# Splitting the first group's sums into steps, and working layer 0's second feed-forward product by seven block products for three of four tile pairs

## What was changed

The second product of layer 0 is worked by seven block products for the pairs of output tiles (0,4), (1,5) and (2,6); tiles 3 and 7 stay plain, in halves. A pair's seven products have 16 matmul calls of 256 columns each. VectorE makes four weight sums for each pair, into slots 1 and 2 of the ring, and hidden sums into one buffer that is rewritten; `first_block`, `lower_left`, `lower_right` and `upper_right` add the results to x. The pieces of the modulation are spread between them. The slots of the weights ring change. In `ffn_first` the sums of the first group are made one per step, at the steps in `ROWS_AT` and `SUMS_AT`, and in layer 0 the norm of the second half of the tokens moves into steps 0 and 1.

```diff
-    RING1_SLOT += [3, 0, 1] * 4
-    RING1 += [("f2", _l, b) for b in ((0, 1, 2, 3, 4, 5, 6, 7), (0, 4, 1, 5, 2, 6, 3, 7))[_l]]
-    RING1_SLOT += ([3, 0, 1, 2] * 2, [3, 0] * 4)[_l]
+    RING1_SLOT += ([3, 0, 1] * 4, [1, 3, 0] * 4)[_l]
+    RING1 += [("f2", _l, b) for b in (0, 4, 1, 5, 2, 6, 3, 7)]
+    RING1_SLOT += ([3, 0] * 4, [1, 3] * 4)[_l]
...
+        SUMS_AT, ROWS_AT = ((4, 5, 7, 8), (13, 14, 15)), ((10, 11, 13, 14), (6, 7, 9, 12))
+        PAIR_ORDER = ((1, 5, 4, 2, 6, 3, 7), (1, 7, 2, 6, 5, 4, 3), (1, 4, 2, 6, 5, 7))
+        F2A = {(p, k): 7 * p + i for p in range(3) for i, k in enumerate(PAIR_ORDER[p])}
+        F2A.update({(3, 3): 20, (3, 7): 21, (2, 3): 22, (4, 3): 23, (4, 7): 24})
+        F2A_BANK = [n % 6 for n in range(24)] + [2]
...
-                    if l == 1 and i == 0:
-                        root(5)
-                    if l == 1 and i == 1:
-                        scaled(5)
+                    if i == 0:
+                        root((2, 5)[l])
+                    if i == 1:
+                        scaled((2, 5)[l])
...
-            for q in (1, 2):
-                squares(q)
-                root(q)
-                scaled(q)
+            squares(1)
+            root(1)
+            scaled(1)
+            squares(2)
             ffn(0)
+            for p, k in ((0, 1), (0, 5), (1, 1), (1, 5), (2, 1), (2, 5)):
+                n = F2A[p, k]
+                act.wait_ge(sm["f2_ps"], n + 1)
+                if p:
+                    act.wait_ge(sm["x_done"], X_ORDER.index(("f2", 0, 11 + p if k == 5 else (8, 13)[p - 1])) + 1)
+                A(qa[k // 5], ps[:, F2A_BANK[n], 0:256], ACT.Copy).then_inc(sm["q_sb"], 1)
+            act.wait_ge(sm["x_done"], X_ORDER.index(("f2", 0, 6)) + 1)
...
-            mean_square(2)
-            normed(2)
...
-            def row_sums(l, g):
+            def row_sum(l, g, i):
                 s, value = ring1_landed(("g1", l, g))
-                dve.wait_ge(r1_in[s], value)
                 a11, a12, a21, a22 = (ring1[s][:, 1024 * i:1024 * i + 1024] for i in range(4))
                 n = WS_BASE[l] + 4 * g
-                if g:
-                    dve.wait_ge(sm["f1_ps"], F1_BASE[l] + 32 + 10 * g - 4)
-                V.tensor_tensor(h_s1, a21, a22, add).then_inc(sm["ws_ready"], 1)
-                V.tensor_tensor(a21, a11, a21, sub).then_inc(sm["ws_ready"], 1)
-                dve.wait_ge(sm["ws_ready"], n + 2)
-                V.tensor_tensor(a11, h_s1, a11, sub).then_inc(sm["ws_ready"], 1)
-                dve.wait_ge(sm["ws_ready"], n + 3)
-                V.tensor_tensor(a12, a12, a11, sub).then_inc(sm["ws_ready"], 1)
-
-            def first_sums(l):
-
-                n = T_BASE1[l]
+                dst, x, y, op = ((h_s1, a21, a22, add), (a21, a11, a21, sub), (a11, h_s1, a11, sub), (a12, a12, a11, sub))[i]
+                if i == 0:
+                    dve.wait_ge(r1_in[s], value)
+                    if g:
+                        dve.wait_ge(sm["f1_ps"], F1_BASE[l] + 32 + 10 * g - 4)
+                if i >= 2:
+                    dve.wait_ge(sm["ws_ready"], n + i)
+                V.tensor_tensor(dst, x, y, op).then_inc(sm["ws_ready"], 1)
+
+            def first_sum(l, i):
+
+                dst, x, y, op = ((h_t1, h_t1, h_b11, sub), (h_t2, h_b22, h_t1, sub), (h_t3, h_t2, h_b11, sub), (h_t4, h_b21, h_t2, sub))[i]
                 dve.wait_ge(sm["h_done"], 8 * (2, 6)[l] + 8)
-                V.tensor_tensor(h_t3, h_b22, h_t1, sub).then_inc(sm["t_ready"], 1)
-                dve.wait_ge(sm["t_ready"], n + 1)
-                V.tensor_tensor(h_t1, h_t1, h_b11, sub).then_inc(sm["t_ready"], 1)
-                dve.wait_ge(sm["t_ready"], n + 2)
-                V.tensor_tensor(h_t2, h_b22, h_t1, sub).then_inc(sm["t_ready"], 1)
-                dve.wait_ge(sm["t_ready"], n + 3)
-                V.tensor_tensor(h_t4, h_b21, h_t2, sub).then_inc(sm["t_ready"], 1)
+                if i:
+                    dve.wait_ge(sm["t_ready"], T_BASE1[l] + min(i, 2))
+                V.tensor_tensor(dst, x, y, op).then_inc(sm["t_ready"], 1)
...
+                    if i == 0:
+                        mean_square((2, 5)[l])
+                    if i == 1:
+                        normed((2, 5)[l])
...
-                    if i == 13:
-                        row_sums(l, 0)
-                    if i == 14:
-                        first_sums(l)
+                    if i in ROWS_AT[l]:
+                        row_sum(l, 0, ROWS_AT[l].index(i))
+                    if i in SUMS_AT[l]:
+                        first_sum(l, SUMS_AT[l].index(i))
+                if l:
+                    first_sum(l, 3)
...
+                    if l == 0 and m:
+                        dve.wait_ge(sm["u_free"], U_BASE[0] + 16 + 2 * m)
+                        V.tensor_tensor(u_t1[:, m - 1, :], u_t1[:, m - 1, :], u_b11[:, m - 1, :], sub)
...
+            def weight_sum(p, n):
+
+                k = WS_ORDER[p][n]
+                wx, wy = (ring1[ring1_landed(("f2", 0, c))[0]] for c in (p, p + 4))
+                a11, a12, a21, a22 = wx[:, 0:2048], wx[:, 2048:], wy[:, 0:2048], wy[:, 2048:]
+                if n == 0:
+                    for c in (p, p + 4):
+                        s, value = ring1_landed(("f2", 0, c))
+                        dve.wait_ge(r1_in[s], value)
+                if p:
+                    dve.wait_ge(sm["f2_ps"], F2A[p - 1, {1: 5, 3: 7, 2: 6, 4: 3}[k]] + 1)
+                if n >= 2:
+                    dve.wait_ge(sm["ws_ready"], WS2_BASE[0] + 4 * p + n)
+                x, y, op = {1: (a21, a22, add), 3: (a11, a21, sub), 2: (ws0[1], a11, sub), 4: (a12, ws0[2], sub)}[k]
+                V.tensor_tensor(ws0[k], x, y, op).then_inc(sm["ws_ready"], 1)
+
+            def hidden_sum(n):
+
+                x, y, op = {0: (u_b22, u_t1, sub), 1: (u_b21, u_t24, sub), 2: (u_b21, u_t24, sub), 3: (u_t24, u_b11, sub),
+                            4: (u_t24, u_b11, add), 5: (u_b21, u_t24, sub), 6: (u_b21, u_t24, sub), 7: (u_t24, u_b11, sub)}[n]
+                if n:
+                    dve.wait_ge(sm["t_ready"], T2_BASE[0] + n)
+                V.tensor_tensor(u_t24, x, y, op).then_inc(sm["t_ready"], 1)
...
+            def first_block(p):
+
+                dve.wait_ge(sm["q_sb"], 2 * p + 1)
+                chain(to_x(p, 0, qa[0]))
+                to_x(p, 0, made(p, 2)).then_inc(sm["x_done"], 1)
+
+            def lower_left(p):
+
+                chain(V.tensor_tensor(ua_s, ua[1], made(p, 4), add))
+                to_x(p + 4, 0, ua_s).then_inc(sm["x_done"], 1)
+
+            def lower_right(p):
+
+                dve.wait_ge(sm["q_sb"], 2 * p + 2)
+                chain(V.tensor_tensor(ua[1], ua[1], qa[1], add))
+                to_x(p + 4, 1, ua[1]).then_inc(sm["x_done"], 1)
+
+            def upper_right(p):
+
+                chain(V.tensor_tensor(ua[0], ua[0], made(p, 3), add))
+                to_x(p, 1, ua[0]).then_inc(sm["x_done"], 1)
...
+            dve.wait_ge(sm["u_free"], U_BASE[0] + 48)
+            chain(V.tensor_tensor(u_t1[:, 15, :], u_t1[:, 15, :], u_b11[:, 15, :], sub))
+            weight_sum(0, 0)
+            hidden_sum(0)
+            hidden_sum(1)
+            for n in (1, 2, 3):
+                weight_sum(0, n)
+            mod_columns(8)
+            made(0, 4)
+            hidden_sum(2)
+            pieces(2)
+            first_block(0)
+            pieces(3)
+            chain(V.tensor_tensor(ua[0], qa[0], made(0, 6), add))
+            hidden_sum(3)
+            pieces(2)
+            dve.wait_ge(sm["q_sb"], 2)
+            pieces(3)
+            chain(V.tensor_tensor(ua[1], ua[0], made(0, 7), add))
+            chain(V.tensor_tensor(ua[0], ua[0], qa[1], add))
+            upper_right(0)
+            lower_left(0)
+            lower_right(0)
...
+            lower_right(2)
+            V.tensor_tensor(u_t1, u_t1, u_b11, add).then_inc(sm["t_ready"], 1)
+            mod_columns(11)
+            dve.wait_ge(sm["mod_cols"], 12)
+            chain(V.tensor_tensor(small[:, 9, :], modc[:, 64:72], vA[:, 120:128], mul))
+            chain(V.memset(hp[:, :, 0:PAD], 0.0))
+            whole(20, 0, 3)
+            whole(21, 0, 7)
...
-                pe.wait_ge(sm["t_ready"], T_BASE1[l] + 4)
...
+                        if m == 0 and n < 4:
+                            pe.wait_ge(sm["t_ready"], T_BASE1[l] + n + 1)
...
+            def layer_product(p, k, w, x):
+
+                n = F2A[p, k]
+                w = w.rearrange("p (k n) -> p k n", k=16)
+                for f in range(16):
+                    if (p, k, f) == (2, 3, 8):
+                        norm(3)
+                    ins = mm(ps[:, F2A_BANK[n], 0:256], w[:, f, :], x[:, f, :], start=(f == 0), stop=(f == 15))
+                ins.then_inc(sm["f2_ps"], 1)
...
-            for i in range(10):
-                ffn_out(0, i)
-            for g in range(4):
-                wp(0, g)
-            ffn_out(0, 10)
-            ffn_out(0, 11)
+
```

(173 more changed lines are left out.)

81 lines of the change are left out of this document (28 added, 53 removed).

## The computation

```python
def sq_relu_mlp(h, w1, w2):
    u = jax.nn.relu(jnp.einsum("bsd,df->bsf", h, w1))
    return jnp.einsum("bsf,fd->bsd", u * u, w2)

def first_block(x, c, ...):                      # S=512 rows, d=1024, d_ff=4096, DEPTH=2
    cond = jax.nn.silu(c)
    for i in range(DEPTH):
        mod = jnp.einsum("bd,de->be", cond, w_mod[i]) + b_mod[i]
        sh_m, sc_m, gt_m, sh_f, sc_f, gt_f = jnp.split(mod, N_MOD, axis=-1)
        h = modulate(rms_norm(x, norm_mix_g[i]), sh_m, sc_m)
        y = recurrent_mixer(h, ...) if i % 2 == 0 else pool_mixer(h, ...)
        x = x + gt_m[:, None, :] * y
        h = modulate(rms_norm(x, norm_ffn_g[i]), sh_f, sc_f)
        x = x + gt_f[:, None, :] * sq_relu_mlp(h, ffn_w1[i], ffn_w2[i])
    return rms_norm(x, final_norm_g)

def reference(...):
    x = first_block(x, c, ...)
    return second_block(x, ...)   # two attention layers, each with 16 experts; not touched
```

## Baseline

| | before |
|---|---|
| time, median of 3 runs (lowest, highest) | 2738.97 us (2737.97, 2740.61) |
| the profiled execution: its time, its span | 2744.29 us, 2742.5 us |
| PE busy | 2551.3 us, 93% |
| DVE busy | 1060.8 us, 39% |
| ACT busy | 478.0 us, 17% |
| mean granted TensorE clock | 0.974 of full |

### Profiler output for the unedited kernel

The page is one execution under the profiler, slowest core; times in us unless marked ns, Lnnn a source line. Parts: engine busy times, 40 slices in busy tenths (PEclk is TensorE's granted clock), DMA queues, the critical chain, the costliest instruction groups (busy, mean ns, idle before and its releaser), DMA issues.

```text
span 2742.5 us, 26344 instructions
## 1 busy us (share of the span) xinstructions
PE 2551.3 (93%) x10815; PEld 1496.5 (55%) x10815; DVE 1060.8 (39%) x1864; ACT 478.0 (17%) x992; POOL 123.3 (4%) x232
## 2 busy tenths in 40 slices
PE   8999899999999999999969998898999969998898
PEld 4467787478888888555533333333455533333333
DVE  5764664314666654335651221112235551221112
ACT  2432121002212101224510000001124510000000
POOL 1310000100000000010000000000000000000000
PEclk9999999999999999999989999999999989999999
DMA  9623656632334324220248999999020249999997
GB/s 335 220 94 108 215 177 176 202 97 79 106 105 121 81 62 142 74 94 31 97 183 352 402 409 406 413 420 411 34 95 29 105 180 362 404 402 410 413 421 308
DMA packets 181543, 601.73 MB, mean 219 GB/s; under 512 B 8832, under 2 KB 123184, under 8 KB 156848
## 3 DMA queue, kind: packets, MB, share of 16 engines
q1 hardware_dynamic: 163392, 544.59, 52.2%
q0 software_dynamic: 16736, 51.20, 5.8%
q10 hardware_dynamic: 1296, 4.25, 0.4%
HBM read 593.72 MB, written 6.29 MB: 219 GB/s over the span
## 4 chain that ended last, share of the span: by engine, by line
PE 75%; DMA 19%; DVE 4%; ACT 1%; issue 1%; SPq 0%; POOL 0%; DVEq 0%; ACTq 0%
DMA arena<-in_w_down 18%; PE ps L1820 10%; PE ps L1839 8%; PE ps L2297 8%; PE ps L1862 7%; PE ps L2309 6%; PE ps L1973 5%; PE ps L2221 4%; PE ps L1792 3%; PE ps L1967 3%; PE ps L1692 2%; PE ps L1741 2%; PE ps L1716 2%; PE ps L1986 2%; PE ps L2141 2%; PE ps L2320 1%
## 5 line engine op out<-in xcount | busy, mean ns | idle before, releaser
L2297 PE MATMUL ps<-arena 128*64 128x512 f32 x2048 | 456.8, 599 | 25.9 <-DMA arena<-in_w_up 24.2
L2297 PEld LDWEIGHTS ps<-arena 128*64 128x64 f32 x2048 | 149.5, 138 | 317.0 <-issue 267.1
L2309 PE MATMUL ps<-arena 128*64 128x512 f32 x1024 | 243.8, 633 | 55.9 <-DMA arena<-in_w_down 54.5
L1820 PE MATMUL ps<-arena 128*128 128x256 f32 x1280 | 282.7, 384 | 13.2 <-DVE arena L1127 13.2
L1820 PEld LDWEIGHTS ps<-arena 128*128 128x128 f32 x1280 | 246.8, 193 | 48.4 <-issue 13.9
L1839 PE MATMUL ps<-arena 128*128 128x256 f32 (+1 forms) x768 | 222.1, 451 | 1.4 <-ACT arena L596 1.4
L2309 PEld LDWEIGHTS ps<-arena 128*64 128x64 f32 x1024 | 85.0, 145 | 212.3 <-issue 210.6
L1862 PE MATMUL ps<-arena 128*128 128x256 f32 x896 | 193.6, 379 | 0.0
L1839 PEld LDWEIGHTS ps<-arena 128*128 128x128 f32 x768 | 145.5, 190 | 74.7 <-issue 59.8
L1862 PEld LDWEIGHTS ps<-arena 128*128 128x128 f32 x896 | 170.2, 190 | 23.1
L1612 DVE TENSOR_SCALAR arena<-ps,arena 128x512 f32<-128x512 f32 x32 | 22.6, 747 | 282.3 <-PE ps L2309 282.3
(11 more groups left out here) (401 smaller groups left out, 2776.5 us busy)
## 6 DMA issues: line engine op xcount, KB each, us to landing
arena<-in_w_gate SPq DMA_DIRECT2D x64, 2048.0 KB, 44.3
arena<-in_w_up SPq DMA_DIRECT2D x64, 2048.0 KB, 40.5
arena<-in_w_down SPq DMA_DIRECT2D x64, 2048.0 KB, 38.7
arena<-in_ffn_w SPq DMA_DIRECT2D x24, 2048.0 KB, 9.5
arena<-in_w_mod POOLq DMA_DIRECT2D x80, 512.0 KB, 5.2
arena<-in_ffn_w SPq DMA_DIRECT2D x32, 1024.0 KB, 7.6
arena<-in_w_in SPq DMA_DIRECT2D x10, 1536.0 KB, 11.5
arena<-in_w_mod SPq DMA_DIRECT2D x4, 2048.0 KB, 20.0
```

The lines of the kernel that those rows point to most:

```text
L1820: ins = mm(ps[:, i % 6, 0:256], src[:, k, P * j:P * j + P], x[:, k, :], start=(k == 0), stop=(k == 3))
L2297: ins = mm(ps[CAP * half:CAP * half + CAP, bank, :], xsT[:, 4 * q + k, :], wv[:, k, 512 * half:512 * half + 512], start=(q == 0 and k == 0 ...
L2309: ins.append(mm(ps[CAP * par:CAP * par + CAP, YE_BANK[half], :], hT2[par][:, k, CAP * q:CAP * q + CAP], w[par][0][:, k, 512 * half:512 * h ...
```

## A guess before measuring

TensorE was taken to bound the kernel where the change acts. Fewer matmuls 21 us, plus waits and clock 17, minus new wait 5, minus small waits 3, gave 30 us less: 2709 us, 2700 to 2721 in 8 of 10 cases.

## On the chip

About level: a run takes 0.45% less time than it did.

| | before | after |
|---|---|---|
| time, median of 5 runs each (lowest, highest) | 2740.61 us (2737.97, 2742.22) | 2726.30 us (2725.24, 2730.61) |
| the profiled execution: its time, its span | 2744.29, 2742.5 us | 2725.24, 2723.4 us |
| PE busy | 2551.3 us, 93% | 2532.5 us, 93% |
| DVE busy | 1060.8 us, 39% | 1140.0 us, 42% |
| ACT busy | 478.0 us, 17% | 479.0 us, 18% |

The ratio of after to before is 0.9955, 95% interval 0.9941 to 0.9968. The kernel became 14.3 us faster, about half of the forecast 30 us, and its time lies above the stated range of 2700 to 2721 us.

A forecast was written before the change was run, and what follows sets the result against it.

The forecast's parts named there:

- Fewer matmuls, 21 us: Layer 0's second product: 928 records of 256 columns instead of 1024, 200.5 us instead of 222.1, so 21 us less.
- Small waits in the block products, 3 us: Layer 0's second product: each VectorE sum fits behind a product; with modulation pieces between them, 3 us of small waits.
- Layer 1's pairs show no wait with the same sums, so layer 0's will show little: Support for the 3 us of small waits: layer 1's pairs, with the same sums, show no wait at all.
- The waits of the plain steps and the group products, 17 us with the clock: ffn_first: about 4 of 5.2 us back in plain steps, 11 of 13.2 in group products, 2 from the clock.
- The clock term: Granted clock of 0.79 behind the first wait cost about 3 us; 2 us counted back.
- A new wait in layer 1, 5 us: Layer 1 wants its first weight sum in step 6, weights are issued after step 7: 5 us of new wait.
- The way to a slower kernel, 2775 us: Late modulation pieces delay sums in VectorE's stream; all 66 us bare gives about 2775 us; slower by over 0.2%: 0.03.

## Review

### Why the prediction was right in direction and wrong in size

The kernel was forecast to become 30 us faster, 2709 us, and became 14.3 us faster, 2726.3 us. The main cause: layer 0's second product, rewritten with seven block products, took 232.8 us against 235.6 us before, not some 215 us. TensorE waited 8.6 us in it (2.33, 2.60 and 3.71 us), and its records were 9.5 us slower than at full rate (154.7 us for 672 against 145.2), mainly because its granted clock fell behind these waits: to 0.50, which is 1.2 GHz, for the first microseconds, and to means of 0.81 and 0.83 over the 15 us behind the first and the third. The waits came with the modulation pieces that VectorE multiplies up out of streamed weights (w_mod) beside the products. Two of them were for sums that stood behind a late piece in VectorE's stream, the third for weights of the product itself, whose loads shared the DMA engines with those of the pieces. With the last 24 loads of w_mod left out (layer 1's modulation is then made from older weights), and every VectorE instruction kept, the same stage took 216.6 us and the kernel 2711.0 us: those loads cost the stage 16.2 us.

- **Fewer matmuls, 21 us.** The count was right (928 records in place of 1024 at 256 columns), and the saving exists: without those loads the stage was 19.0 us shorter than before. In the changed kernel 2.8 us of it arrived. With the split of the first product's sums alone, and the second product plain, the kernel took 2726.7 us, the same as the whole change.
- **Small waits in the block products, 3 us.** This is the step that failed. The prediction compared a hidden sum of 4.4 us with a product of 6.9 us and concluded that each fits behind one. They do fit. But it priced the 24 pieces of the modulation as work among them, and not as waits for data: VectorE stood idle 6.1 us and 5.0 us for w_mod ahead of sums that TensorE needed. The trace of the kernel before had this lateness already, 23.8 us of VectorE's waiting for w_mod in the same stage and up to 5.2 us at a time; it was free there, as no matmul waited for VectorE. The measured price was 8.6 us of waits and 9.5 us of slower records, of which 7.8 us came back with the waits gone (146.9 us against 154.7): 18 us in place of 3. About 6.5 us of it belong to the third wait: with TensorE's wait for those weights put one product later, and nothing else changed, the stage took 226.3 us.
- **Layer 1's pairs show no wait with the same sums, so layer 0's will show little.** True of the trace (both kernels have 0.0 us there) but not transferable: no weights for the modulation stream in beside layer 1's pairs, and with them left out in layer 0 its block products too had only 0.4 us of waits beyond the 1.4 us that the plain product has at its start. In layer 0 the two streams share the DMA engines. A load of 2 MB for the second product took 13.3 us with the pieces' loads beside it and 9.0 us without. The Trainium skill, "DMA: Bandwidth & Descriptors", section "Issuing engines are not separate DMA queues", says that transfers started by different engines run on the same 16 DMA engines and interleave; here one stream is issued by GpSimd and the other by SyncE, and the trace agrees, by those 13.3 and 9.0 us.
- **The waits of the plain steps and the group products, 17 us with the clock.** Mechanism and size of the waits were right: 5.2 us became 1.2 us and 13.2 us became 2.0 us, 15.2 us where 15 were forecast. The clock term was too small, 2 us: the same records of the group products took 5.5 us less (277.2 against 282.7), those of the plain steps 2.8 us less (112.6 against 115.4), together 8.3 us.
- **A new wait in layer 1, 5 us.** Right in cause and size. VectorE asked in step 6 for weights that are issued only after step 7, stood 11.5 us, and TensorE waited 5.93 us in the pool product. With these sums made in steps 10, 12, 13 and 14 the wait vanished, layer 1's plain steps took 67.8 us in place of 75.5, and the kernel 2716.8 us. What the prediction left out is the clock behind this wait (the pool product took 3.55 us in place of 1.89), and 2.3 us more of waiting ahead of a norm in the same steps. So the net of this step and the one before, 12 us by the forecast and 13.4 us by the landmarks of the two traces, is close in part by luck: a gain from the clock 6 us larger than forecast stands against 5 us of losses that the forecast had not counted.
- **The way to a slower kernel, 2775 us.** Its mechanism, late pieces holding back the sums behind them, is what happened in two of the three waits, 4.9 us and the low clock behind them, and not for all 66 us of sums: two sums were late enough for TensorE to wait. The third wait has another mechanism: a load that shared the DMA engines with the pieces' loads, and a wait for it placed one product too early.

Late arrival and shared traffic both take part; how the 16.2 us divide between them stays open. With the pieces put behind the sums and nothing else changed, the early waits fell from 4.9 to 2.4 us but the wait for the next weights grew from 3.7 to 9.6 us, and the kernel stayed at 2727.4 us. With TensorE's wait for those weights also put one product later, and layer 1's sums late, it took 2707.9 us. That is 34.7 us below the kernel before beside it, close to what the forecast gives without its new wait in layer 1 (21 + 17 - 3 = 35 us), but again by terms that offset each other: the second product was 12.6 us shorter where 18 us were forecast, and the first product's clock gave back more than the forecast 2 us (its group products alone 5.5 us, 277.2 us against 282.7).

### What to carry to other kernels

Work that waits for a stream of loads has two prices on an in-order engine: its own time, and the lateness of its data, which falls on everything behind it; put it behind the instructions that the bounding engine needs next, and read the idle time before it, not only its busy time. Before more loads or tighter products share a stretch, add up what its DMA engines must bring in the time that is left, and put each wait for a load right ahead of its first use. When matmuls are removed, ask whether the waits left in the gaps are long enough to lower TensorE's clock: here 8.6 us of waits cost some 8 us more in slow matmuls. And read in the old trace how late such loads land, even where the lateness is free: it is no longer free once the bounding engine waits for that stream.

### What the runs showed of the hardware

- A lowered clock followed each of the three waits in layer 0's second product, of 2.33 to 3.71 us. Behind 2.33 us the clock stood at 0.50 from 504.6 to 510 us and at 1.00 from 512 us on; the 15 us from 505 us on ran at a mean of 0.81. Behind 2.60 us it was 0.50 from 538 to 540 us, behind 3.71 us 0.50 from 559.2 to 565 us (0.83 over 560 to 575 us). Ahead of the first wait stood 16 matmuls of one column (1.84 us), ahead of the other two 32 records and more of 256 columns. Behind waits of 1.36 and 1.05 us (the run with the pieces behind the sums) 32 records took 7.14 us and 160 took 34.78 us, the full rate. The wait alone does not decide it: in layer 1, behind 2.55 us ahead of the norm, 80 records took 17.57 us (full rate) in the changed kernel, and behind 2.54 us 19.25 us in the run with the pieces behind the sums, with the clock at 0.50 from 686 to 688 us. The Trainium skill, "TensorE: Matmul & The Clock Gate", section "What's actually happening", tells of two states of the clock, 1.2 GHz after idle time and 2.4 GHz when busy; the slow records behind the waits agree with that.
- Sending the same bytes at another time moved a wait and did not remove it: with the pieces put behind the sums the last wait in the second product went from 3.71 to 9.63 us, while the early ones shrank from 4.93 to 2.41 us. The 2 MB loads of that stretch landed in 15.4 us there, in 13.3 us in the changed kernel, and in 9.0 us without the pieces' loads.
